# Routing and experts in one block, tile 1's token numbers from a one-hot of its ranks, and expert weights issued at the projection's head

## The diff under test

Routing no longer opens a block: `route` returns its parts as functions, and the expert block calls them at the head of each engine's program. The PSUM banks are allocated once for both. The register load of the tile count moves from the head of each engine's program to behind its routing part, where it waits for a semaphore `used_ready`. Tile 1's token numbers no longer come from `tok_of`: VectorE makes a second one-hot from the ranks of expert 1, TensorE multiplies it with the token numbers after the first of eight chunks of tile 0's pick, and GpSimd gathers by the result. In the second block the projection's SyncE program issues its early expert weights ahead of the wait for the split projection weights, and the last prefetches wait for parts of the routing that read what they overwrite.

```diff
 def out_rows(...):
                 if not centred:
                     sp.dma_start(gain_cols[0], gain_cols[1]).then_inc(wr_in, 16)
+                    early(sp)
                     sp.wait_ge(lo_ready, 2 * KD - READY)
                 for to, of in loads:
                     sp.dma_start(to, of).then_inc(vec_in, 16)
-                if early:
+                if centred and early:
                     early(sp)
...
 def route(...):
-        with nc.Block() as block:
...
+        def used_tiles(eng):
+            eng.wait_ge(used_ready, 1)
+            return eng.value_load(k.used[0:1, 0:1], min_val=E, max_val=NT)
...
+            for n, c in enumerate(sorted(range(KD), key=turned_at)):
...
+                if n % 4 == 3:
+                    ins.then_inc(picked_x, 1)
+                if n == 0:
+                    pe.wait_ge(second_ready, 1)
+                    for g in range(GROUPS):
+                        for tt in range(TT):
+                            ins = pe.matmul(tbank[g * S:(g + 1) * S, NT:NT + 1], second_oh[:, tt, :], k.c("tok")[:, tt:tt + 1],
+                                            start=(tt == 0), stop=(tt == TT - 1))
+                    ins.then_inc(second_picked, 1)
...
+            step(dve.scalar_tensor_tensor(second_rank[:], ranks[:, :, 1], 1.0, M[:, :, 1], ALU.add, ALU.mult))
+            dve.tensor_tensor(second_oh[:], bc(k.c("iota")[:, 1:S + 1], 1, TT), bc(second_rank[:], 2, S),
+                              ALU.is_equal).then_inc(second_ready, 1)
...
+            dve.wait_ge(second_picked, 1)
+            second = tbank[0:GROUPS * S, NT:NT + 1]
...
+                dve.tensor_scalar(second_of[:], second, float(GROUPS), k.c("row_half"), ALU.mult, ALU.add).then_inc(second_index, 1)
...
 def experts_moving(...):                    # experts: alike
-                used = pe.value_load(k.used[0:1, 0:1], min_val=E, max_val=NT)
...
+                routing.gpsimd(pool)
                 pool.indirect_dma_start(xg[1][:], None, parts, bass.IndirectOffsetOnAxis(
-                    ap=k.tok_of[:, 1:2], axis=0), ...
+                    ap=routing.second_of[:], axis=0), ...
+                pool.wait_ge(routing.index_ready, 1)
+                used = routing.used(pool)
...
+                routing.tensor(pe)
                 pe.sem_inc(x_turned, 1)
+                used = routing.used(pe)
...
-                dve.sem_inc(xT_v, 1)
-                k.rest_of_routing(dve)
+                routing.vector(dve)
+                routing.rest(dve)
+                used = routing.used(dve)
...
+                routing.scalar(act, xT_v, xT_s)
+                used = routing.used(act)
...
 class CombineAndNorm:
     def scale_rows(self, act):
+        act.wait_ge(self.k.rows_stored, 16 * TT)
...
         def late(sp):
+            sp.wait_ge(routing.picked_x, 2)
             for e in (5, 6):
                 sp.dma_start(w2[e][:], d["dn2"][e]).then_inc(w2_in[e], 16)
+            sp.wait_ge(routing.tok_done, 1)
+            sp.wait_ge(routing.exp_ready, 2)
             sp.dma_start(w1[6][1][:], d["gu2"][6][:, 5 * 2 * FF:]).then_inc(w1_in[6], 16)
```

More of the change, by code:

```diff
@@ L7 @@
 from contextlib import ExitStack, nullcontext
+from dataclasses import dataclass
 import numpy as np
@@ L1781, in first_loads, with route @@
         sp.dma_start(w2[e][:], w_dn[e]).then_inc(w2_in[e], 16)
-def route(k, name, E, G, S, lg, ctx, loads, retired, row_tile):
+def route(k, name, E, G, S, lg, ctx, loads, retired, row_tile, banks):
     nc = k.nc
@@ L1802, in route @@
     k.exp_of = k.sb(ctx, f"{name}_exp_of", [1, NT - E], I32)
+    second_of = k.sb(ctx, f"{name}_second_of", [GROUPS * S, 1], U32)
     k.used = k.sb(ctx, f"{name}_used", [1, 1], I32)
@@ L1825, in route @@
         pos, q, over, own = (k.sb(s, f"{name}_{n}", [P, 2, TT]) for n in ("pos", "q", "over", "own"))
-        first_rank = k.sb(s, f"{name}_first_rank", [P, TT])
-        first_oh = k.sb(s, f"{name}_first_oh", [P, TT, S])
+        first_rank, second_rank = (k.sb(s, f"{name}_{n}_rank", [P, TT]) for n in ("first", "second"))
+        first_oh, second_oh = (k.sb(s, f"{name}_{n}_oh", [P, TT, S]) for n in ("first", "second"))
         ohr = k.sb(s, f"{name}_ohr", [P, 2, TT, S])
         ohj = k.sb(s, f"{name}_ohj", [P, 2, TT, NT])
-        rbank, totals, tbank = (k.ps(s, f"{name}_{n}") for n in ("rbank", "totals", "tbank"))
@@ L1831, in route @@
-        pick = [k.ps(s, f"{name}_pick{h}") for h in range(2)]
+        rbank, totals, tbank, pick = banks
         (step_d, diff_ready, exp_ready, m_ready, rank_done, oh_ready, tok_done, bits_ready, xg_ready, first_ready, picked_x,
-         xT_ready) = (
+         used_ready, index_ready, second_ready, second_picked, second_index) = (
             k.sem(f"{name}_{n}") for n in ("step", "diff", "exp", "mready", "rank", "oh", "tok", "bits", "xg", "first", "pick",
-                                           "first_xT"))
@@ L1836, in route @@
-        with nc.Block() as block:
[L1837 to L1854, removed]
-                for tt in range(TT):
[L1856 to L1938, removed]
-                step(dve.scalar_tensor_tensor(base[:], cum[:], E - 1.0, extra[:], ALU.add, ALU.subtract))
-                step(dve.tensor_tensor(picked[:].rearrange("p i t e -> p i (t e)"), flat, bc(rbank[:, 0:TT * E], 1, 2), ALU.mult))
-                step(dve.reduce_sum(pos[:], picked[:], AX))
-                step(dve.tensor_tensor(pairs, both, bc(base[:], 1, 2 * TT), ALU.mult))
-                step(dve.reduce_sum(tile[:], picked[:], AX))
-                step(dve.tensor_tensor(past[:].rearrange("p i t j -> p (i t) j"), bc(pos[:].rearrange("p i t -> p (i t)"), 2, J),
-                                       bc(full[:], 1, 2 * TT), ALU.is_ge))
-                step(dve.reduce_sum(q[:], past[:], AX))
-                step(dve.tensor_scalar(over[:], q[:], 1.0, None, ALU.min))
-                step(dve.tensor_tensor(tile[:], tile[:], own[:], ALU.subtract))
-                step(dve.tensor_tensor(tile[:], tile[:], over[:], ALU.mult))
-                step(dve.tensor_tensor(own[:], own[:], q[:], ALU.add))
-                step(dve.tensor_tensor(tile[:], tile[:], own[:], ALU.add))
-                step(dve.scalar_tensor_tensor(r[:], q[:], -float(S), pos[:], ALU.mult, ALU.add))
-                for i in range(2):
-                    step(dve.tensor_tensor(ohj[:, i], bc(k.c("iota")[:, 0:NT], 1, TT), bc(tile[:, i], 2, NT),
-                                           ALU.is_equal))
-                    step(dve.tensor_tensor(ohj[:, i], ohj[:, i], bc(k.c("tok"), 2, NT), ALU.mult))
-                    dve.tensor_tensor(ohr[:, i], bc(k.c("iota")[:, 0:S], 1, TT), bc(r[:, i], 2, S),
-                                      ALU.is_equal).then_inc(oh_ready, 1)
-                step(dve.tensor_scalar(k.used[:], cum[0:1, E - 1:E], float(E), None, ALU.add))
-                dve.wait_ge(tok_done, 1)
-                if GROUPS == 1:
-                    step(dve.tensor_scalar(k.tok_of[:], tbank[0:S, 0:NT], float(NO_TOKEN), None, ALU.add))
-                else:
-                    step(dve.tensor_scalar(k.tok_of[:], tbank[:, 0:NT], float(GROUPS), k.c("row_half"), ALU.mult, ALU.add))
-                    step(dve.tensor_scalar(empty[:], tbank[:, 0:NT], -0.5, float(NO_ROW), ALU.is_gt, ALU.mult))
-                dve.wait_ge(exp_ready, 2)
@@ new lines, in route, with loads_of_routing, clear_and_fill @@
+                                           "used", "index", "second", "second_picked", "second_index"))
+        def used_tiles(eng):
+            eng.wait_ge(used_ready, 1)
+            return eng.value_load(k.used[0:1, 0:1], min_val=E, max_val=NT)
+        def loads_of_routing(sp):
+            loads(sp)
+        def clear_and_fill(pool):
+            for sem in retired[1]:
+                pool.sem_clear(sem)
+            for x in k.xg:
+                pool.memset(x[:], 0.0).then_inc(xg_ready, 1)
+            pool.wait_ge(k.rows_stored, 16 * TT)
+            pool.wait_ge(xg_ready, 2)
+            pool.wait_ge(second_index, 1)
@@ new lines, in pick_first @@
+        def pick_first(pe):
+            pe.wait_ge(bits_ready, 3)
+            pe.wait_ge(m_ready, 1)
+            flat = M[:].rearrange("p t e -> p (t e)")
+            for tt in range(TT):
+                pe.matmul(totals[:, 0:E], ones[:], M[:, tt, :], start=(tt == 0), stop=(tt == TT - 1))
+            pe.matmul(rbank[:, 0:TT * E], before[:], flat, start=True, stop=False)
+            for tt in range(1, TT):
+                ins = pe.matmul(rbank[:, tt * E:TT * E], ones[:], flat[:, 0:(TT - tt) * E], start=False, stop=(tt == TT - 1))
+            ins.then_inc(rank_done, 1)
+            pe.wait_ge(first_ready, 1)
+            turned_at = lambda c: (c % PER * GROUPS + c // PER) * S
+            for n, c in enumerate(sorted(range(KD), key=turned_at)):
+                at = turned_at(c)
+                for tt in range(TT):
```

(172 more changed lines are left out.)

## The computation

```python
def hier_moe(h, w_rg, b_rg, w_re, b_re, w_gate, w_up, w_down):
    p_group = jax.nn.softmax((h @ w_rg + b_rg).astype(f32), -1)
    g_idx, g_prob = jnp.argmax(p_group, -1), jnp.max(p_group, -1)
    e_logits = (h @ w_re + b_re).reshape(bsz, s, N_GROUPS_MOE, EXPERTS_PER_GROUP)
    e_in_group = jnp.take_along_axis(e_logits, g_idx[..., None, None], axis=2)[..., 0, :]
    top_logits, top_idx = lax.top_k(e_in_group, TOP_K_IN_GROUP)
    top_w = jax.nn.softmax(top_logits, -1) * g_prob[..., None]
    expert_id = g_idx[..., None] * EXPERTS_PER_GROUP + top_idx
    gates = jnp.sum(jax.nn.one_hot(expert_id, N_EXPERTS) * top_w[..., None], axis=-2)
    for e in range(N_EXPERTS):
        hid = jax.nn.silu(h @ w_gate[e]) * (h @ w_up[e])
        y = y + gates[..., e:e + 1] * (hid @ w_down[e])
```

## The kernel as it stood

| | before |
|---|---|
| time, median of 3 runs (lowest to highest) | 1429.73 us (1425.29 to 1430.09) |
| the profiled execution's own time; span | 1431.09 us; 1429.2 us |
| TensorE busy | 1243.0 us (87%) |
| VectorE, ScalarE, GpSimd busy | 697.6, 464.4, 423.6 us |
| mean granted TensorE clock | 0.936 |
| second block: expert weights issued by the projection | 1117.40 to 1120.49 us |
| second block: TensorE's waits for gate and up weights, 1165 to 1429 us | 15.8 us in 10 waits |
| second block: last weight load of the chain ends; last tile's output | 1391.08 us; 1399.84 us |

### Profiler output for the unedited kernel

One profiled execution on the slowest core, in us unless ns is written; L12 is line 12 of the kernel. 1 busy time (PEld: TensorE's weight loads), 2 busy tenths in 40 slices (PEclk: granted clock), 3 DMA queues, 4 the chain that ended last, 5 costly groups with the idle time before them and its releaser, 6 DMA issues. The chain is left out here.

```text
span 1429.2 us, 24919 instructions
## 1 busy us (share of the span) xinstructions
PE 1243.0 (87%) x9948; PEld 955.5 (67%) x9948; DVE 697.6 (49%) x1269; ACT 464.4 (32%) x1021; POOL 423.6 (30%) x356
## 2 busy tenths in 40 slices
PE   7998768969999268899999999999998959998871
PEld 6776446868888167759979978778786745554440
DVE  5797794554444656563745537682233351111113
ACT  4543343223333164442252343423322311211110
POOL 5364311311110252213414234234343212332223
PEclk9998989979999679999999999999998969999996
DMA  7300093168997603101212222322131799999985
GB/s 279 96 23 1 24 330 128 53 256 323 377 377 289 218 21 120 59 2 66 77 73 100 77 75 75 121 89 78 49 111 64 286 420 387 419 418 419 420 358 184
DMA packets 65108, 262.26 MB, mean 184 GB/s; under 512 B 8343, under 2 KB 18199, under 8 KB 52192
## 3 DMA queue, kind: packets, MB, share of 16 engines
q1 hardware_dynamic: 54176, 233.73, 42.8%
q0 software_dynamic: 9024, 20.67, 4.2%
q10 hardware_dynamic: 1792, 6.29, 1.2%
HBM read 241.38 MB, written 29.43 MB: 189 GB/s over the span
## 5 line engine op out<-in xcount | busy, mean ns | idle before, releaser
L1685 POOL TENSOR_TENSOR block_w_lo<-block_w,block_w_hi 128x512 fp32r<-128x512 f32 x100 | 135.5, 1357 | 209.5 <-ACT block_w_hi L1660 209.5
L2419 PE MATMUL e_gu<-e_w,r_xT 128*64 128x256 f32 x896 | 109.6, 400 | 18.2 <-DMA e_w<-in_gu 15.8
L1660 ACT ACTIVATE block_w_hi<-block_w 128x512 fp32r<-128x512 f32 x100 | 63.0, 631 | 176.2 <-PE dil_bank L255 112.8
L253 PE MATMUL dil_bank<-block_w_hi,xT_hi 128*128 128x512 f32 x288 | 115.7, 402 | 4.4 <-PEq L810 4.4
L254 PE MATMUL dil_bank<-block_w_lo,xT_hi 128*128 128x512 f32 x288 | 113.8, 395 | 0.0
L255 PE MATMUL dil_bank<-block_w_hi,xT_lo 128*128 128x512 f32 x288 | 113.7, 395 | 0.0
L2419 PEld LDWEIGHTS e_gu<-e_w,r_xT 128*64 128x64 f32 x896 | 65.7, 144 | 53.6 <-DMA e_w<-in_gu 17.7
L253 PEld LDWEIGHTS dil_bank<-block_w_hi,xT_hi 128*128 128x128 f32 x288 | 77.5, 269 | 8.3 <-issue 4.7
L254 PEld LDWEIGHTS dil_bank<-block_w_lo,xT_hi 128*128 128x128 f32 x288 | 77.7, 270 | 3.6
L255 PEld LDWEIGHTS dil_bank<-block_w_hi,xT_lo 128*128 128x128 f32 x288 | 77.5, 269 | 3.7
L2481 DVE TENSOR_TENSOR e_prod<-e_sg,e_gu 128x128 f32<-128x128 f32 x32 | 9.2, 288 | 137.3 <-ACT e_sg L2513 137.3
(11 more groups left out here) (531 smaller groups left out, 3050.4 us busy)
## 6 DMA issues: line engine op xcount, KB each, us to landing
e_w<-in_gu SPq DMA_DIRECT2D x44, 2048.0 KB, 20.5
e_w<-in_dn SPq DMA_DIRECT2D x48, 1024.0 KB, 21.6
block_w<-in_w_dil SPq DMA_DIRECT2D x9, 2048.0 KB, 8.1
block_w<-in_w_out SPq DMA_DIRECT2D x4, 2048.0 KB, 9.6
block_w<-in_w_gates SPq DMA_DIRECT2D x4, 2048.0 KB, 11.1
w_t<-in_w_in_t SPq DMA_DIRECT2D x12, 512.0 KB, 3.7
slot_rows<-blank SPq DMA_DIRECT2D x12, 512.0 KB, 5.7
slot_rows<-e_y ACTq DMA_DIRECT2D x16, 384.0 KB, 9.1
```

Source lines behind the costliest of these rows:

```text
L253: pe.matmul(out, lhs[0], rhs[0], start=first, stop=False)
L1660: act.activation(wh[:, j % RING, 0:width[i]], k.w[:, slot, c, 0:width[i]], ACT.Copy).then_inc(hi_ready, 1)
L1685: pool.tensor_tensor(wl[:, j % RING, 0:width[i]], k.w[:, (q0 + i) % 2, c, 0:width[i]], wh[:, j % RING, 0:width[i]].bitcast(F32), ALU.subtr ...
L2419: ins = pe.matmul(gubank[t % 2][g * S:(g + 1) * S, 0:2 * FG], xT[t % 2][:, turned_at(c):turned_at(c) + S], w1_piece(slot.of[t], w, 2 * FG) ...
```

## On the chip

Run time went down by 0.56%.

| | before | after |
|---|---|---|
| time, median (lowest to highest) | 1429.73 us (1425.29 to 1432.96), 7 runs | 1420.63 us (1417.95 to 1426.06), 7 runs |
| ratio to before, 95% interval | | 0.9944 [0.9927, 0.9961] |
| the profiled execution's own time; span | 1431.09 us; 1429.2 us | 1417.95 us; 1416.1 us |
| first block: routing's first VectorE step to tile 2's gate projection | 39.15 us | 35.36 us |
| second block: routing's first VectorE step to the first refill of a down slot (the first load of new down weights into a freed slot) | 33.81 us | 27.85 us |

The kernel is 0.4 to 0.7% faster. The two stages that the change touches are 3.8 and 5.6 us shorter.

The account below looks back on a forecast made before the run. Two limits side by side in the second block's expert stage: TensorE, about 6.3 us a tile, and DMA queues streaming weights into seven slots. Sum: 1429.7 - 5.5 (second block) - 4.5 (first block), near 1420 us; range 1411 to 1429 us.

Parts of the forecast that it names:

- Second block, 5.5 us, from an earlier start of tile 1 and a faster projection: Second block's expert stage: tile 1 starts near 1173 us instead of 1177.42 us, its projection one microsecond shorter; about 5.5 us.
- VectorE would end the wait: Second block, before tile 1: with the gather under tile 0, VectorE's rest of routing, to 1171.72 us before, sets the start.
- First block, 4.5 us, from the barrier, the gather's gap and part of the slow projection: First block: barrier, 2.14 us gap and part of the 5.39 us gate projection (2.81 us later) make about 4.5 us.
- The limit: First block: the gain is limited by splitting the first down weights on ScalarE and VectorE; no separate size given.
- The barrier: Between routing and experts: the change takes it away; counted within the first block's 4.5 us, with no size alone.
- Early bytes mostly find the slots full, and their transfer is not saved: Second block's weight stream: bytes moved to the projection's head mostly find seven full slots; their 23 us are not saved.
- The DMA stream inherits what TensorE wins: Second block: the weight stream gains the same about 5.5 us, because its first refills come that much earlier.
- The way to the other side, register loads that cost more than the barrier did: Both blocks: longer VectorE routing and tile-count loads cost more than the barrier; about 5 us lost, 1435 us; slower 0.09.

Follow-up runs that it names:

- one block alone: The whole change without the second one-hot and without the early weights, so routing and experts merged in one block only; median 1429.22 us, ratio 0.999 to the kernel before.

## Review

### Why the prediction was right, and which step of it missed

The forecast was 1420 us, from about 5.5 us in the second block and 4.5 us in the first; the medians gave 1420.63 us, and 1423.44 us in a second measurement. Whether the gain is over 0.5%, which the prediction held likelier than not, stays open: the two ratios put it at 0.56 and 0.40%, with intervals from 0.21 to 0.73%. The main cause of the gain is the one that the sum rested on: tile 1's row gather now runs under tile 0, because its token numbers no longer wait for the whole routing. With that one part, the second one-hot, taken out in both blocks, the merged block and the early weights left in, TensorE waited 4.63 and 4.13 us for the gather again, and the kernel took 0.9982 [0.9967, 0.9996] of the time before, where the whole change takes 0.9944 [0.9927, 0.9961] and, in a second measurement, 0.996 [0.9942, 0.9979]; only the first of these two is clear of it. Put on the merged block alone, without the early weights, the one-hot took the ratio from 0.999 to 0.9982 and 0.9969 and the second block, from routing's first step to the end, from 277.6 to 274.0 and 275.1 us. It was not tried without the merged block, so the two are shown together only.

Point by point:

- *Second block, 5.5 us, from an earlier start of tile 1 and a faster projection.* From routing's first step, tile 1's projection began 21.2 us later instead of 26.0 us, and took 3.85 instead of 5.29 us. The stretch to the end became 5.6 us shorter in one profile and 4.6 us in another. That VectorE would end the wait was right, but not that the rest of routing would: routing's last step and ScalarE's output for tile 0 both ended 0.8 us before VectorE went on. In between it loads the tile count into a register, a load that moved in line behind routing, and TensorE waited 0.87 us. That this load is the gap is read from the program's order and from the same 0.81 to 0.85 us in every merged kernel; no run took it out. That 5.5 us was met so closely is partly luck, since the sum gave the early weights nothing, and without them this stretch was 3.8 and 2.7 us shorter than before.
- *First block, 4.5 us, from the barrier, the gather's gap and part of the slow projection.* It measured 3.8 and 3.5 us. The limit was named rightly: the first down projection waits for its split operands, 1.11 us of TensorE. The term was somewhat too large, and the one-hot's price on TensorE was left out of it: eight matmuls of one column took 1.44 us in the middle of tile 0's pick, whose own matmuls took 8.75 us at a granted clock of 0.50 and 0.66, after 6.93 us at 0.78. So tile 0's gate projection began 17.75 us after routing's first step, against 15.31 us with one block alone.
- *The barrier.* One block alone, without the one-hot and the early weights, took 0.999 [0.9979, 1.0002] of the time before. In the second block it started tile 0 1.7 us sooner after the routing, and tile 1 gave that back: TensorE waited 5.12 us for its gather instead of 3.91 us, and its projection took 6.12 us instead of 5.29 us.
- *Early bytes mostly find the slots full, and their transfer is not saved.* This step held for the kernel as it was and missed for the kernel as it became. Put alone on the kernel before, the early weights changed nothing (1430.08 beside 1430.06 us), and the DMA share fell to 0.21 ahead of the first refill. But with the one-hot in place the first refill of a down slot (the first load of new down weights into a freed slot) comes 6 us sooner after routing, before the queues have emptied: without the early weights their share stayed at 1.01 to 1.02 through the refill, which landed 9.2 and 9.8 us after its issue instead of 7.4 and 6.6 us, and from refill to the last weights' landing the stream took 208.7 and 209.4 us instead of 207.0 and 207.6 us. So the early weights are worth about 1.8 us by the stage, and 1.3 us between the medians on one chip, where the intervals of the two ratios overlap.
- *The DMA stream inherits what TensorE wins.* That was true for the most part, and with the early weights only. The first refill came 6.0 us sooner after routing and the end 5.6 us, or 6.2 and 4.6 us in a second profile; without the early weights the refill came 6.3 us sooner in both profiles and the end 3.8 and 2.7 us.
- *The way to the other side, register loads that cost more than the barrier did.* It did not come: tile 0's projection waited 0.23 us where it had waited 2.03 us, and the 0.8 us of VectorE ahead of tile 1 are less than that.

The clock's part shows in the rows of the projections themselves. In the first block the gate projection behind the gather took 5.39 us after a TensorE wait of 2.14 us, at a granted clock of 0.50, the 1.2 GHz level; 4.19 us at a mean of 0.67 after a wait of 4.63 us with the one-hot out; and 2.86 us at 1.00, the 2.4 GHz level, without the wait. In the second block the 32 matmuls took 5.29 us at a mean of 0.69 after a wait of 3.91 us, and now 3.85 us at 1.00. In the first block the longer wait did not have the slower projection behind it, so the wait alone does not tell the price.

Before the change tile 1's gather took 7.1 us from issue to landing, with the queues full of weights (DMA share 1.00 to 1.01), and the median of all gathers of tile rows was 8.2 us; the shortest, 2.7 us, was issued at 1184.07 us, in the stretch in which the DMA share fell to 0.72. The Trainium skill's page "DMA: Bandwidth & Descriptors", section "Anatomy of one DMA — SWDGE (gpsimd) path", puts a transfer issued by GpSimd at about 2.0 us plus the bytes at 436 GB/s; by that page a tile of 64 rows of 4 KB would land in 2.6 us, an estimate. The trace before agrees for the gather of 2.7 us and not for those among the weights, and it is one of the latter that the one-hot hides: it took 8.5 us.

Not settled is how much of the 9.1 us between the first medians each part has to the microsecond: the second measurement of the whole change was 7.0 us faster than before, and the stages of one profile scatter by about a microsecond. Nor is it settled why the merged block with the early weights, but without the one-hot, was 3.5 us shorter in the second block than the merged block alone, while the intervals of their ratios, [0.9967, 0.9996] and [0.9979, 1.0002], overlap. 2.3 us of it lie ahead of the first refill, with a gather wait of 4.13 instead of 5.12 us and a projection of 5.19 instead of 6.12 us; none lies in the stream from refill to last landing, and 1.1 us lie behind it. These are single profiles.

### What to carry to other kernels

When two limits run side by side, a cut at one of them moves the place where the other binds: bytes moved to an earlier, idle stretch were worth nothing when put alone on the kernel before, where a late tile held the buffers, and about 1.8 us by the stage once the tile was no longer late, so such parts are tried together as well as one by one. A gather that only needs part of a long index computation can be given that part by itself, ahead of the rest. The wait that it takes away is also worth the slower matmuls behind the wait (5.29 against 3.85 us here), so add those to the sum, and also the new work on the engines that find the index, and a register load that moves into an engine's line.

### What had not been expected

Stretches that the change does not touch moved by more than some of its parts. From the second block's last projection's router load to routing's first step the profiles took 65.7 to 65.9 us in three kernels and 67.6 to 68.4 us in three others, with the early weights in both groups. The two kernels profiled twice came out alike both times (65.7 and 65.8 us, 68.4 and 68.4 us), so it need not be chance, and what sets it is open. In the kernel before, 32 of the last scoring matmuls there took 1.87 us where the whole change's took 1.13 us, after the same wait of 1.69 us. A single pair of profiles, 13.1 us apart here, is therefore a poor measure of a change of this size; the distance from a stage's first step to its end was steadier.
